# A/B scratch layout by pair of chunks, and a spread-out sample step, in a two-layer RWKV-7/attention kernel

**Profiler page.** One profiled execution on the slowest core, in us unless ns is written; L12 is line 12 of the kernel. 1 busy time (PEld: TensorE's weight loads), 2 busy tenths in 40 slices (PEclk: granted clock), 3 DMA queues, 4 the chain that ended last, 5 costly groups with the idle time before them and its releaser, 6 DMA issues.

```text
span 1126.2 us, 24104 instructions; the slowest of 8 cores (1110.6 to 1126.2 us)
## 1 busy us (share of the span) xinstructions
PE 982.6 (87%) x10166; PEld 887.8 (79%) x10166; DVE 626.5 (56%) x1113; ACT 470.8 (42%) x825; POOL 118.3 (11%) x110
## 2 busy tenths in 40 slices
PE   4579899989999887877678878999999999799996
PEld 3277599988899877865547767998989898699996
DVE  3555939788569964254334777555555654332223
ACT  5247967668323333332223345444434442520001
POOL 0351213212112220000001410000000000000000
PEclk9689999999999978889889999999999999999998
DMA  9942778999775996479986376777678424168884
GB/s 286 269 155 82 268 229 240 251 243 242 178 240 170 231 267 179 114 188 296 315 275 196 134 268 227 282 253 254 251 272 300 148 100 150 42 219 276 287 269 144
DMA packets 174296, 247.54 MB, mean 220 GB/s; under 512 B 76880, under 2 KB 134916, under 8 KB 167406
## 3 DMA queue, kind: packets, MB, share of 16 engines
q1 hardware_dynamic: 159932, 197.13, 56.9%
q10 hardware_dynamic: 10146, 27.84, 8.2%
q0 software_dynamic: 4112, 21.04, 5.6%
HBM read 199.80 MB, written 46.43 MB: 219 GB/s over the span
## 4 chain that ended last, share of the span: by engine, by line
PE 43%; DVE 7%; DMA 3%; ACT 3%; issue 2%; POOL 0%; SPq 0%; DVEq 0%; ACTq 0%
PE t_acc L2629 13%; PE t_acc L2611 7%; PE t_acc L2613 7%; PE t_acc L2612 7%; DMA c_AG<-scr_At 2%; PE c_pU L2043 2%; PE c_pG L2043 2%; DMA c_panels<-in_ada_w 2%; PE t_aux L335 1%; PE c_pD L2043 1%; PE c_pA L2043 1%; PE c_pY L335 1%; DVE t_wL L2496 1%; PE c_pK L2071 1%; DVE t_rs L2961 0%
## 5 line engine op out<-in xcount | busy, mean ns | idle before, releaser
L1433 PE MATMUL kvr_acc<-hxH,kvr_wH 128*128 128x344 f32 x312 | 103.6, 332 | 4.0 <-ACT kvr_work L1490 2.1
L2489 ACT ACTIVATE t_wH<-c_panels 128x1024 fp32r<-128x1024 f32 x76 | 79.8, 1050 | 52.9 <-PE t_acc L2613 52.9
L1435 PE MATMUL kvr_acc<-hxH,kvr_wL 128*128 128x344 f32 x312 | 100.5, 322 | 0.0
L1434 PE MATMUL kvr_acc<-hxL,kvr_wH 128*128 128x344 f32 x312 | 100.4, 322 | 0.0
L2611 PE MATMUL t_acc<-t_AL,t_wH 128*128 128x258 f32 x320 | 92.7, 290 | 4.7 <-DVE t_AL L2903 3.6
L2496 DVE TENSOR_TENSOR t_wL<-c_panels,t_wH 128x1024 fp32r<-128x1024 f32 x76 | 93.4, 1230 | 0.9 <-ACT t_wH L2489 0.9
L2613 PE MATMUL t_acc<-t_AH,t_wL 128*128 128x258 f32 x320 | 91.3, 285 | 0.0
L2612 PE MATMUL t_acc<-t_AH,t_wH 128*128 128x258 f32 x320 | 91.0, 284 | 0.0
L2611 PE MATMUL t_acc<-t_HL,t_wH 128*128 128x258 f32 x288 | 84.8, 295 | 4.0 <-DVE t_HL L2987 4.0
L2612 PE MATMUL t_acc<-t_HH,t_wH 128*128 128x258 f32 x288 | 83.9, 291 | 0.0
L2613 PE MATMUL t_acc<-t_HH,t_wL 128*128 128x258 f32 x288 | 83.8, 291 | 0.0
(11 more groups left out here) (456 smaller groups left out, 2307.3 us busy)
## 6 DMA issues: line engine op xcount, KB each, us to landing
c_panels<-in_tail_panels SPq DMA_DIRECT2D x78, 1024.0 KB, 6.6
t_ada_ring<-in_ada_w SPq DMA_DIRECT2D x24, 1024.0 KB, 8.5
c_panels<-in_ada_w ACTq DMA_DIRECT2D x16, 1024.0 KB, 10.5
ada_ring<-in_ada_w SPq DMA_DIRECT2D x8, 1024.0 KB, 16.3
scr_BK<-kvr_work SPq DMA_DIRECT2D x32, 256.0 KB, 5.7
hx_saved<-hx SPq DMA_DIRECT2D x8, 516.5 KB, 3.3
kvrb_hx<-hx_saved ACTq DMA_DIRECT2D x8, 516.5 KB, 6.4
scr_A<-lora_oa POOLq DMA_DIRECT2D x8, 516.0 KB, 4.3
```

The lines of the kernel that those rows point to most:

```text
L1433: pe.matmul(out, wH[:, s, b, :], net.HH[:, b, t], start=(b == 0), stop=False)
L1434: pe.matmul(out, wH[:, s, b, :], net.HL[:, b, t], start=False, stop=False)
L1435: ins = pe.matmul(out, wL[:, s, b, :], net.HH[:, b, t], start=False, stop=(b == DB - 1))
L2489: act.activation(wH[:, t], ring[:, r, u % 2], ACT.Copy).then_inc(s_whi, 1)
```

**Starting point.**

| what | value |
|---|---|
| median of 3 runs (lowest, highest) | 1146.33 us (1140.53, 1146.63) |
| the profiled execution's own time | 1128.05 us |
| its span, slowest core | 1126.2 us (cores 1110.6 to 1126.2) |
| PE, DVE, ACT, POOL busy in the span | 87%, 56%, 42%, 11% |
| chain of waits: DMA c_AG<-scr_At; DMA c_panels<-in_ada_w | 2%; 2% |
| DMA packets under 2 KB, of 174296 | 134916 |
| 500 to 550 us: landing of c_AG, BK pair, modulation row (median) | 14.1 us, 9.0 and 17.5 us, 10.5 us |
| DMA share and GB/s of 520-530, 530-540, 540-550, 550-560, 570-580, 580-590 us | 0.98, 1.03, 1.01, 1.06, 0.99, 1.04; 314, 290, 343, 253, 350, 295 |
| DMA share and GB/s of 220-240, 240-260 us (stage kvr) | 0.98, 0.93; 257, 238 |
| PE busy in 240-260 us | 18.40 of 20 us |

**Task.**

```python
def ada_params(c, w, b):    # silu(c) @ w + b, cut in 6 modulation vectors
    ...
def wkv7_step(state, inp):
    r_t, w_t, k_t, v_t, a_t, b_t = inp
    sa = jnp.einsum('bhij,bhj->bhi', state, a_t)
    state = (state * w_t[:, :, None, :] + sa[..., None] * b_t[:, :, None, :]
             + v_t[..., None] * k_t[:, :, None, :])
    y = jnp.einsum('bhij,bhj->bhi', state, r_t)
    return state, y
# D = 1024, 16 heads of 64; y is normalised by head, gated, multiplied by w_o;
# then modulation, MLP, the attention layer and its MLP
```

**Patch.** Four things. The scratch of A goes from [block, partition, token] to [partition, pair of chunks, block, 128 tokens], that of B/K from [block, partition, chunk, ...] to [partition, pair, block, ...]; a load of a pair so reads one contiguous run a partition (A: 4 KB for 512 B pieces, B/K: 8 KB for 1 KB pieces), and the store of A writes 512 B pieces where it wrote 4 KB; B/K are stored in 256 B pieces as before. The sample's transfers go from SyncE's queue to GpSimd's. The modulation rows are two a chunk in chunks 3 to 10, their first loads are made in chunks 1 and 2 instead of 3 and 4, and the first strip is turned in chunk 7 instead of 8. The sample's nine operations run two a chunk in chunks 3 to 6, one in 7.

```diff
+        net.sAt = scratch("scr_At", [128, NCH // 2, DB, 2 * C])
+        net.sBK = scratch("scr_BK", [128, NCH // 2, DB, 2, 2, C])
...
-                    sp.dma_start(net.sBK[q, r, :, n ^ h], x[r].rearrange("p (c t) -> p c t", t=C)).then_inc(done, 16)
+                    sp.dma_start(net.sBK[r, :, q, :, n ^ h], x[r].rearrange("p (n i t) -> p n i t", i=2, t=C)).then_inc(done, 16)
...
-                sp.dma_start(net.sAt[q], P[:, s, 0:TOK]).then_inc(s_stA[s], 16)
+                sp.dma_start(net.sAt[:, :, q], P[:, s, 0:SEQ].rearrange("p (n t) -> p n t", t=2 * C)).then_inc(s_stA[s], 16)
...
-        for n, link in enumerate(work):
+        for n in links:
             if n:
                 dve.wait_ge(self.s_dv, n)
-            link().then_inc(self.s_dv, 1)
+            else:
+                dve.wait_ge(self.s_S, 16)
+                dve.wait_ge(self.s_V, 16)
+                dve.wait_ge(self.s_vec, 80)
+            work[n]().then_inc(self.s_dv, 1)
...
-        ADA_ROWS = {4: 2, 5: 2, 6: 2, 7: 2, 8: 3, 9: 3, 10: 2}
-        ADA_TURN = {8: 0, 11: 1}
-        FIRST_LOADS = 3
+        ADA_ROWS = {c: 2 for c in range(3, 11)}
+        ADA_TURN = {7: 0, 11: 1}
+        FIRST_LOADS = 1
+        STEP_LINKS = {3: (0, 1), 4: (2, 3), 5: (4, 5), 6: (6, 7), 7: (8,)}
...
-                    eng.dma_start(AG[at(h), h, :, 2 * s:2 * s + 2].rearrange("p b c t -> p b (c t)"), net.sAt[:, at(h), t].rearrange("b p t -> p b t")).then_inc(s_ld[s], 16)
+                    eng.dma_start(AG[at(h), h, s].rearrange("p b c t -> p b (c t)"), net.sAt[at(h), two]).then_inc(s_ld[s], 16)
...
-                    sp.dma_start(BK[s][:].rearrange("p b c x -> p b (c x)"), net.sBK[:, :, 2 * two:2 * two + 2].rearrange("b p c x t -> p b (c x t)")).then_inc(s_ld[s], 16)
+                    sp.dma_start(BK[s][:], net.sBK[:, two].rearrange("p b c x t -> p b c (x t)")).then_inc(s_ld[s], 16)
...
-                if i == 0:
-                    smp.load(sp)
-                if i == 1:
-                    smp.store(sp)
...
             pool.sem_inc(s_yz, 1)
+            smp.load(pool)
+            smp.store(pool)
...
-                    if c == 2:
-                        smp.step(dve)
+                    smp.step(dve, STEP_LINKS.get(c, ()))
```

More of the change, by code:

```diff
@@ L169, in build @@
         net.hx_saved = scratch("hx_saved", [128, DB, 1 + TOK])
-        net.sL, net.sA, net.sG, net.sRt, net.sAt, net.sKt, net.sVc, net.sBV = (
-            scratch("scr_" + n, [DB, 128, TOK]) for n in ("L", "A", "G", "Rt", "At", "Kt", "Vc", "BV"))
-        net.sBK = scratch("scr_BK", [DB, 128, NCH, 2, C])
+        net.sL, net.sA, net.sG, net.sRt, net.sKt, net.sVc, net.sBV = (
+            scratch("scr_" + n, [DB, 128, TOK]) for n in ("L", "A", "G", "Rt", "Kt", "Vc", "BV"))
+        net.sAt = scratch("scr_At", [128, NCH // 2, DB, 2 * C])
+        net.sBK = scratch("scr_BK", [128, NCH // 2, DB, 2, 2, C])
         net.sM = scratch("scr_M", [NCH, DB, 128, C])
@@ L1033, in stage_kvr @@
             net.AR_left = nc.sbuf_bytes_remaining
-            net.AR0 = first.enter_context(nc.sbuf_tensor("first_AR", [128, DB, 2, 2, C], F32))
+            net.AR0 = first.enter_context(nc.sbuf_tensor("first_AR", [128, 2, DB, 2, C], F32))
         work = sb("work", [128, R_AT + 6 * TOK])
@@ L1188, in first_chunks @@
                         sp.wait_ge(s_vcst[s], 16 * (DB // 2))
-                    sp.dma_start(net.AR0[:, :, 0].rearrange("p b c t -> p b (c t)"), net.sAt[:, :, 0:2 * C].rearrange("b p t -> p b t")).then_inc(s_pre, 16)
-                    sp.dma_start(net.BK0[:].rearrange("p b c x -> p b (c x)"), net.sBK[:, :, 0:2].rearrange("b p c x t -> p b (c x t)")).then_inc(s_pre, 16)
+                    sp.dma_start(net.AR0[:, 0].rearrange("p b c t -> p b (c t)"), net.sAt[:, 0]).then_inc(s_pre, 16)
+                    sp.dma_start(net.BK0[:], net.sBK[:, 0].rearrange("p b c x t -> p b c (x t)")).then_inc(s_pre, 16)
                 if i == 4:
@@ L1775, in __init__ @@
         self.yh, self.sq, self.one, self.two = sb("yh", [HEADS, HD]), sb("sq", [HEADS, HD]), sb("one", [HEADS, 1]), sb("two", [HEADS, 1])
-        self.s_S, self.s_t, self.s_tev, self.s_rows, self.s_vec, self.s_dv = sem("S"), sem("t"), sem("tev"), sem("rows"), sem("vec"), sem("dv")
+        self.s_S, self.s_V, self.s_t, self.s_tev, self.s_rows, self.s_vec, self.s_dv = sem("S"), sem("V"), sem("t"), sem("tev"), sem("rows"), sem("vec"), sem("dv")
         self.s_y, self.s_yh, self.s_n1, self.s_var, self.s_root, self.s_inv, self.s_n, self.s_yT, self.s_kept = (sem(n) for n in ("y", "yh", "n1", "var", "root", "inv", "n", "yT", "kept"))
@@ L1787, in spread @@
     def spread(self, act, banks):
-        act.dma_start(self.V[:], self.net.sVs[0].rearrange("(p r) -> p r", r=self.ROWS)).then_inc(self.s_vec, 16)
+        act.dma_start(self.V[:], self.net.sVs[0].rearrange("(p r) -> p r", r=self.ROWS)).then_inc(self.s_V, 16)
         for n in range(2):
@@ L1793, in spread, with load, step @@
         act.dma_start(self.net.sSmp.rearrange("i s c -> (i s) c"), self.rows[:]).then_inc(self.s_rows, 16)
-    def load(self, sp):
+    def load(self, pool):
         groups = 128 // HEADS
-        sp.dma_start(self.S[:], self.net.io["state_wkv"][0, 0].rearrange("h (g r) j -> (h g) r j", g=groups)).then_inc(self.s_S, 16)
-        sp.wait_ge(self.s_rows, 16)
+        pool.dma_start(self.S[:], self.net.io["state_wkv"][0, 0].rearrange("h (g r) j -> (h g) r j", g=groups)).then_inc(self.s_S, 16)
+        pool.wait_ge(self.s_rows, 16)
         for i in range(5):
             of = self.net.sSmp[i, 0].rearrange("(h d) -> h d", d=HD).unsqueeze(1).to_broadcast([HEADS, groups, HD])
-            sp.dma_start(self.vec[:, i, :], of).then_inc(self.s_vec, 16)
-    def step(self, dve):
+            pool.dma_start(self.vec[:, i, :], of).then_inc(self.s_vec, 16)
+    def step(self, dve, links):
         At, Rt, Bt, Kt, P = (self.vec[:, i, :] for i in range(5))
@@ L1809, in step @@
         S, t1, t2, t3, sa, y = self.S[:], self.t1[:], self.t2[:], self.t3[:], self.sa[:], self.y[:]
-        dve.wait_ge(self.s_S, 16)
-        dve.wait_ge(self.s_vec, 96)
         work = [
@@ L1823, in step, with store @@
         assert len(work) == self.LINKS
-        for n, link in enumerate(work):
+        for n in links:
             if n:
                 dve.wait_ge(self.s_dv, n)
-            link().then_inc(self.s_dv, 1)
[L1829 to L1835, removed]
+            else:
[3 more added lines that the diff above has]
+            work[n]().then_inc(self.s_dv, 1)
+    def store(self, pool):
+        pool.wait_ge(self.s_dv, self.LINKS)
+        pool.dma_start(self.net.io["out_wkv_sample"].rearrange("h (g r) j -> (h g) r j", r=self.ROWS), self.S[:]).then_inc(self.s_out, 16)
+        pool.dma_start(self.net.sYs.rearrange("(p r) -> p r", r=self.ROWS), self.y[:]).then_inc(self.s_y, 16)
+        pool.wait_ge(self.s_y, 16)
+        pool.dma_start(self.yh[:], self.net.sYs.rearrange("(h d) -> h d", d=HD)).then_inc(self.s_yh, 16)
     def normal(self, dve):
@@ L1886, in stage_scan @@
         net.sems.append(net.s_late)
-        AR = [net.AR0, sb("AR1", [128, DB, 2, 2, C])]
+        AR = [net.AR0, sb("AR1", [128, 2, DB, 2, C])]
         W = [[net.W0, sb("W1", [128, 2, DB, HD])], [sb(f"W{n}", [128, 2, DB, HD]) for n in (2, 3)]]
@@ L1915, in stage_scan @@
             net.P = late.enter_context(nc.sbuf_tensor("c_near_values", [128, DB, TN], F32))
-        AG = sb("AG", [128, 2, DB, BODY, C])
+        AG = sb("AG", [128, 2, BODY // 2, DB, 2, C])
         assert nc.sbuf_bytes_remaining == net.AR_left
@@ L1973, in columns @@
                 for h in range(2):
-                    eng.dma_start(AG[at(h), h, :, 2 * s:2 * s + 2].rearrange("p b c t -> p b (c t)"), net.sAt[:, at(h), t].rearrange("b p t -> p b t")).then_inc(s_ld[s], 16)
+                    eng.dma_start(AG[at(h), h, s].rearrange("p b c t -> p b (c t)"), net.sAt[at(h), two]).then_inc(s_ld[s], 16)
                 return
-            for n, src in enumerate((net.sAt, net.sRt)):
-                eng.dma_start(AR[s][:, :, n].rearrange("p b c t -> p b (c t)"), src[:, :, t].rearrange("b p t -> p b t")).then_inc(s_ld[s], 16)
+            for n, src in enumerate((net.sAt[:, two], net.sRt[:, :, t].rearrange("b p t -> p b t"))):
+                eng.dma_start(AR[s][:, n].rearrange("p b c t -> p b (c t)"), src).then_inc(s_ld[s], 16)
         eight = lambda p: p[:].rearrange("p b x -> p (b x)").rearrange("p (b t) -> p b t", b=DB)
@@ L2052, in grams @@
                 for b, h in both[8 * half:8 * half + 8]:
-                    ins = mm(pG[h][:, b - 4 * half, :], BK[s][at(h), b, cc, :], AR[s][at(h), b, :, cc, :], h, 0, True, True)
+                    ins = mm(pG[h][:, b - 4 * half, :], BK[s][at(h), b, cc, :], AR[s][at(h), :, b, cc, :], h, 0, True, True)
                 ins.then_inc(s_G, 1)
@@ L2063, in key_grams @@
                 for b, h in both:
```

(10 more changed lines are left out.)

**Effect.** Run time went down by 1.3%.

| | before | after |
|---|---|---|
| median of the timed runs, same rounds | 1140.53 us (1134.53 to 1146.63) | 1123.42 us |
| ratio, 95% interval | | 0.9869 [0.9838, 0.9900] |
| profiled execution's span, slowest core (all cores) | 1126.2 us | 1119.4 us (1106.0 to 1119.4) |
| DMA packets; of them under 2 KB | 174296; 134916 | 166328; 125972 |
| chain of waits, DMA's share | 3% | 1% |

The kernel became 1.3% faster, about 15 us. One of the five runs after took 1175.91 us, with the cores of one die at a granted clock of 0.81 to 0.82 where the others had 0.93 to 0.95, and the ratio leaves it out.

A forecast was written before the change was run, and what follows sets the result against it. The scan's chain through TensorE, ScalarE and VectorE was taken to set the pace, with DMA engines full from about 520 to 590 us. 11 + 1.3 - 1.5 gave about 11 us less, or some 13: forecast 1134, range 1124 to 1143 us.

The forecast's parts named there:

- A chunk whose data are there takes 9.58 us: Scan: time from one U to the next (528.71 to 538.29) for a chunk with its two modulation rows.
- 9.4 us undisturbed: Scan: length assumed for each chunk once its loads come in time.
- the forecast's 37.6 us for the four chunks: Scan, from chunk 7 on: the four chunks' length at an undisturbed 9.4 us each, 15 us less than before.
- the 15 us that undisturbed chunks would give: Scan, from chunk 7 on: four chunks at 37.6 us in place of 52.5 us.
- I take 11 of it, because 3 MB a chunk in 9.4 us still asks for over 300 GB/s: Scan, four chunks from chunk 7 on: 11 us gained of 15, since the DMA demand stays high.
- The 52.5 us that it started from: Scan, kernel before: length of the four chunks from 538.29 to 590.80 us, with late A and two late modulation rows.
- I expect a pair's 1.5 MB to cost some 2 to 3 us less: Scan loads of A and B/K: 4 KB and 8 KB runs save 2 to 3 us a pair of chunks.
- Chunk 3, 1.3 us for the sample's nine operations: Scan, chunk 3 (10.60 us): spreading the operations into VectorE's idle time gains about 1.3 us.
- 1.5 us charged to the stage before the scan: Stage kvr: A stored in 512 B pieces on nearly full DMA may delay weights and reloads, costing 1.5 us.
- the strongest case against the change: Scattered A stores delay every kvr block 2 us or more, scan landings stay late: about 1152 us; slower given 0.06 chance.
- the 13 us named beside it: Whole kernel: gain of some 13 us if the scan keeps nearly all of its saving.

**Why the prediction came out right, and where its steps missed.**

**The main cause.** In the scan two kinds of loads came late in turn, the modulation rows and A, and the change makes both early enough. With the layouts alone chunks 3 to 11 took 88.1 us, and with the modulation rows' schedule alone 90.1 us, for 88.0 us before; with both (the sample's part left as before) they took 74.3 us, and with all three parts 71.9 us. That is 16.1 us of the scan, and the kernel became 1.3% (15 us) faster. Each of the three parts alone left the kernel 0.4% slower by the ratio. TensorE waited 6.2 to 8.9 us for rows and up to 4.1 us for A by core before, and 0.4 to 5.3 us for rows and never for A after.

**The modulation rows were late by their place in the order.** A row is issued when a chunk's U is ready and its slot of the ring of four has been used; the old schedule took three rows in chunks 8 and 9. So it needed rows that it had issued in the same chunk. ScalarE's queue in the kernel before shows it: three rows go out at 567.45, at the U of chunk 9 that uses two of them, and the last at 580.08 in chunk 10, which uses it.

```profile
567.44 0.60 ACT L2189 ACTIVATE c_U<-c_pU 128x512 f32<-128x512 f32 x1 [9.33 <-PE c_pU L2043]
567.45 1.31 ACTq L326 DMA_DIRECT2D c_panels<-in_ada_w  x3
...
580.07 0.60 ACT L2189 ACTIVATE c_U<-c_pU 128x512 f32<-128x512 f32 x1 [8.47 <-PE c_pU L2043]
580.08 0.33 ACTq L326 DMA_DIRECT2D c_panels<-in_ada_w  x1
```

The row issued at 580.08 was needed 5.3 us later, when TensorE had multiplied the row before it, and it landed after 9.1 us. With two rows in every chunk from 3 on, each is issued a chunk before its use. In the kernel after, the rows that chunk 5 uses were issued at the U of chunk 4, 13.3 us before TensorE came to them:

```profile
511.97 0.82 ACTq L327 DMA_DIRECT2D c_panels<-in_ada_w  x2
```

```profile
525.25 1.92 PE L336 MATMUL c_pY<-c_panels,c_silu 128*32 128x512 f32 x16
```

The rows came no faster for it: on the slowest core they landed after 10.5 us before and 12.1 us after (medians; at most 13.8 and 17.9 us). With the layouts alone changed they landed after 11.1 us, and TensorE still waited 7.9 to 9.6 us for them in every core: cheaper pieces did not help, an earlier issue did. Whether the earlier start or the even spread of the rows counts for more was not taken apart.

**A was late because its 512 B pieces shared the engines with the rows.** Loads of A have about two chunks to land, 15.6 us at 7.8 us each. Before, the slowest one took 20.9 to 23.2 us in seven cores of eight. With the rows issued earlier and the old layouts it took 20.0 to 32.6 us in the sixteen cores of two kernels; TensorE waited for it up to 17.8 us in a core where the sample's part was changed too, and up to 27.4 us where it was not. With the whole change it took 12.7 to 15.5 us and no core waited. Large pieces of A alone do not secure that: with the sample's part left as before it took 12.5 to 21.0 us, and with B/K's layout left as before 16.9 to 23.3 us, and TensorE waited for it up to 6.2 and 7.1 us. "Each SDMA engine round-robins between the queue rows it has work for, at *packet* granularity", says the Trainium skill, "DMA: Bandwidth & Descriptors", section "Queues, rings and completion order", where a packet is a group of descriptors. The landings agree with it so far: beside a queue of rows that moved 14.51 MB in 500 to 570 us, for 12.93 MB before, A landed sooner once its own pieces had grown. That this turn-taking is the cause was not isolated. A MB on SyncE's queue also cost 4.02 to 4.75 us of the 16 engines in the four kernels with small pieces, and 3.16 to 3.43 us in the three with both new layouts (the slowest core of each, 500 to 570 us).

**A wait cost more than its length.** In the kernel before, TensorE stood idle for 4.08 us before 543.52 us, for A. Its granted clock was 1.00 until 542 us and 0.50 from 543 to 548 us, that is 1.2 GHz for 2.4, and 1.00 again from 550 us. In those few us eight matmuls on K took 1.97 us, and in the kernel after, at a clock of 1.00, 1.09 us. The first two lines are of before, the last two of after:

```profile
543.52 1.65 PE L2043 MATMUL c_pG<-c_AG,first_BK 64*64 64x64 f32 x26 [4.08 <-DMA c_AG<-scr_At]
546.76 1.97 PE L2071 MATMUL c_pK<-const,first_BK 128*128 128x128 f32 x8
```

```profile
538.25 0.97 PE L2045 MATMUL c_pG<-c_AG,first_BK 64*64 64x64 f32 x26
540.09 1.09 PE L2073 MATMUL c_pK<-const,first_BK 128*128 128x128 f32 x8
```

Between chunks 7 and 11 the granted clock was 0.90 before and 0.96 after, and 0.83 with the rows' schedule alone, where A was awaited longest (medians of the cores). So the scan gained more than the waits for data that went away.

**Step by step.**

- "A chunk whose data are there takes 9.58 us", and 9.4 us undisturbed, a value that no row shows: as the length of an undisturbed chunk it is too long. Chunks without waits last 7.8 us (in the kernel after, chunk 3 to 4 and 4 to 5: 7.78 and 7.77 us), with their two modulation rows. In the kernel before, the chunk that this was read from, chunk 6, held 1.3 us in which TensorE waited for nothing that the profile shows. Such gaps, 1 to 2 us in some chunks, are there after too; with 0.4 to 5.3 us of waiting for rows they are part of why chunks 7 to 11 still take 37.8 us and not 31. That this is the forecast's 37.6 us for the four chunks is in part luck.
- Of the 15 us that undisturbed chunks would give, "I take 11 of it, because 3 MB a chunk in 9.4 us still asks for over 300 GB/s": the deduction of 4 us was the step that cost most. The 52.5 us that it started from was the slowest scan of the eight cores, core 5, and on that core chunks 7 to 11 went from 53.3 to 38.0 us (U to U on ScalarE), 15.3 us less. The DMA engines did move what was asked, 326 GB/s in 500 to 570 us on the slowest core after. By the median of the cores the gain was 11.4 us, from 49.2 to 37.8 us; that 11 meets it comes from two baselines that differ.
- "I expect a pair's 1.5 MB to cost some 2 to 3 us less", by the new layouts: the saving was there, 1.3 to 2.0 us by the cost of a MB (3.16 us for 4.02 before and for 4.52 with only the layouts put back), but the gain did not come by it. The prediction took it as time of the DMA engines, with B/K two thirds of it. With only B/K's layout put back the scan gave up 0.6 us; with A's as well, 10.0 us; and both layouts alone gained nothing. What counted was when A landed, and that the rows were early too. The prediction named both, but nowhere that neither is worth anything without the other.
- Chunk 3, 1.3 us for the sample's nine operations: too small. With that part put back, chunks 3 to 7 took 37.2 us for 34.1, 3.1 us more, of which chunks 7 to 11 gave back 0.7. The prediction compared with the 9.4 us above. Chunk 3 itself went from 10.60 to 7.78 us on the slowest core. It also left out the sample's transfers on SyncE's queue: the next pair's B and K were issued 7.4 to 8.9 us after chunk 0's U before, and 2.91 us after it in the kernel after, in every core.
- 1.5 us charged to the stage before the scan, and as the strongest case against the change a delay of 2 us or more for every block of that stage, by the scattered stores of A: neither was seen. Chunk 0's U stands at 475.3 us before and 475.8 after. The layouts alone, at 482.8 us, lie 0.4 to 2.0 us behind three kernels of the same rounds without them, and within each of these four kernels the cores lie 12 to 16 us apart there, so a cost of up to about 2 us is not ruled out.
- The terms add up to 10.8 us, and the forecast of 1134 takes 12 us from 1146.33 us, between that sum and the 13 us named beside it. The ratio gives 15 us less, 1131 us on the same footing, within the range. The measured median of 1123.42 us lies 0.6 us below the range of 1124 to 1143 us, because the kernel before took 1140.53 us in those rounds. All three terms, 11, 1.3 and -1.5 us, erred to the same side; the forecast held since its range was wide enough for that.

**Open.** The three single parts are each 0.4% slower by their ratios (4 to 5 us), with 0.1 us more in the scan for the layouts, 2.1 us for the rows' schedule and 2.6 us for the sample's part, against a kernel before that was profiled on another chip. What the rest is, up to 4 us for the layouts alone, was not found. What the gaps are in which TensorE waited for nothing that the profile shows is open too.

**What to carry to other kernels.**

When several streams feed one chain, list for each load when it is issued, when it lands and when it is first used; the one that is awaited now hides the next. Here each of the three parts by itself gained nothing, and two together gained 1%: judge such parts in pairs before dropping one. For a ring, count slots against uses: a schedule that uses three slots of four in one chunk asks for rows in the chunk that issues them, and cheaper pieces for the other loads did not mend that. Of two layouts, try first that of the load with the least lead and the smallest pieces, and not that with the most bytes; which of the two properties counted was not separated. Look also at which unrelated transfers stand ahead of a load in its queue. Where TensorE waits, read its granted clock behind the wait: part of the price is there.

**What the runs showed of the hardware that was not expected.**

- Pieces of 512 B to 1 KB next to a stream of large packets: 4.02 to 4.75 us of all 16 engines for a MB, for 3.16 to 3.43 us with 4 and 8 KB pieces. 256 KB of A in 512 B pieces landed after up to 32.6 us; in 4 KB pieces after up to 15.5 us with the whole change, and up to 23.3 us where B/K were still read in 1 KB pieces.
- Storing 512 KB in 512 B pieces in place of 4 KB ones, eight times, in a stage with a DMA share of 0.93 to 0.98, moved that stage's end by 0.5 us in one comparison, and by 0.4 to 2.0 us against three kernels in the other.
- After TensorE had idled for 4.08 us, its granted clock was 0.50 from 543 to 548 us, the lower of its two levels (1.2 GHz for 2.4), where it had been 1.00 before; the eight matmuls on K then took 1.97 us for 1.09.
- The issue of two 256 KB loads of 512 B pieces once held SyncE's queue for 11.34 us beside the modulation rows (2.31 us at 530.06 us), with all but the layouts changed, and 1.08 us in 4 KB pieces, in the kernel after. SyncE's timeline of the one and of the other:

```profile
544.83 2.28 SPq L1994 DMA_DIRECT2D c_BK<-scr_BK  x1
547.57 11.34 SPq L1977 DMA_DIRECT2D c_AG<-scr_At  x2
```

```profile
532.00 0.33 SPq L1995 DMA_DIRECT2D c_BK<-scr_BK  x1
537.76 1.08 SPq L1978 DMA_DIRECT2D c_AG<-scr_At  x2
```
